# A chunked delta rule: transposes by VectorE replaced by matmuls into PSUM

### What is the reference?

```python
def gated_delta_chunked(q, k, v, g, beta):
    ...
    kb = k * beta[..., None]
    a_mat = jnp.where(strict, jnp.einsum('bhnid,bhnjd->bhnij', kb, k) * decay, 0.0)
    eye = jnp.eye(C, dtype=jnp.float32)
    t_mat = lax.linalg.triangular_solve(a_mat + eye, jnp.broadcast_to(eye, a_mat.shape),
                                        left_side=True, lower=True)
    u = t_mat @ (v * beta[..., None])
    w = t_mat @ (kb * jnp.exp(gc)[..., None])
    ...
    def chunk_step(S, xs):
        u_n, w_n, q_n, intra_n, k_n, gl_n = xs
        v_new = u_n - w_n @ S
        o_n = q_n @ S + intra_n @ v_new
        S = S * jnp.exp(gl_n)[..., None, None] + jnp.einsum('bhcd,bhce->bhde', k_n, v_new)
        return S, o_n
```

### What does the change do?

Transposed powers are no longer made by VectorE `transpose`. `PaT` is turned into `Pa` by a product with the identity (new step 3), and ScalarE copies it out. `PbT` and the second `PaT` are computed as products of their own (an `each4` more in steps 4 and 5), and VectorE copies them from PSUM. `Tm` is made by a product with the identity (new step 8) and a ScalarE copy; later it is kept up to date by its own product (an `each4` more in step 10, four matmuls more in step 12) and a subtraction by VectorE. The counts of the semaphores follow. Five blocks of eight and one of four matmuls are new in each of the 16 turns.

```diff
--- before.py
+++ after.py
@@ -1313,7 +1313,7 @@
 
             def first_inverse(G):
 
-                pool.wait_ge(inv_dve, 15 * G + 1)
+                pool.wait_ge(inv_dve, 13 * G + 1)
                 pool.tensor_tensor(Um[:, :, :], bc(ident_h, 1, 4), PaT[:, :, :], ALU.subtract).then_inc(um_ready, 1)
 
             def decode_pads(G):
@@ -1493,15 +1493,15 @@
                 elif n == 2:
                     act.wait_ge(k_turned, G + 1)
                     nc.scalar.activation(ktok[:, :, :], B[1][:, 0:2 * P], ACT.Copy).then_inc(k_copied, 1)
-                elif n in (4, 5, 6):
-                    dst, bk, k = {4: (Pb, 0, 1), 5: (Pa, 2, 2), 6: (Pb, 1, 4)}[n]
-                    act.wait_ge(inv_pe, 13 * G + k)
+                elif n in (3, 4, 5, 6, 8):
+                    dst, bk, k = {3: (Pa, 3, 1), 4: (Pb, 0, 2), 5: (Pa, 2, 4), 6: (Pb, 1, 7), 8: (Tm, 2, 11)}[n]
+                    act.wait_ge(inv_pe, 19 * G + k)
                     nc.scalar.activation(dst[:, :, :], B[bk][:, 0:2 * P], ACT.Copy).then_inc(inv_act, 1)
                 elif n == 7:
-                    act.wait_ge(inv_pe, 13 * G + 7)
+                    act.wait_ge(inv_pe, 19 * G + 10)
                     nc.scalar.activation(Nm[:, :, :], B[0][:, :], ACT.Copy).then_inc(inv_act, 1)
                 elif n == 14:
-                    act.wait_ge(inv_pe, 13 * G + 13)
+                    act.wait_ge(inv_pe, 19 * G + 19)
                     nc.scalar.activation(UF[0:HP, :, HP:P], B[0][0:HP, 0:2 * P].rearrange("p (m n) -> p m n", m=4),
                                          ACT.Copy, scale=-1.0).then_inc(inv_act, 1)
                 elif n == 16:
@@ -1646,7 +1646,7 @@
                 return lambda m_, b: t[block(b), m_, block(b)]
 
             def step(G, n):
-                inv = lambda s, k: pe.wait_ge(s, (5 if s is inv_act else 15) * G + k)
+                inv = lambda s, k: pe.wait_ge(s, (7 if s is inv_act else 13) * G + k)
                 if n == 0:
                     pe.wait_ge(silu_done, 2 * G + 2)
                     after(pe, outer_dve, 16 * G)
@@ -1672,62 +1672,75 @@
                     for c in range(2):
                         m = nc.tensor.transpose(B[1][:, c * P:(c + 1) * P], qk[:, 1, c * P:(c + 1) * P], ident)
                     m.then_inc(k_turned, 1)
+                elif n == 3:
+                    inv(inv_dve, 1)
+                    pe.wait_ge(v_copied, G + 1)
+                    each4(B[3], half(PaT), lambda m_, b: ident_h[block(b), :]).then_inc(inv_pe, 1)
                 elif n == 4:
 
+                    inv(inv_act, 1)
+                    pe.wait_ge(st_copied, G + 1)
+                    pe.wait_ge(k_copied, G + 1)
+                    each4(B[0], half(PaT), half(Pa)).then_inc(inv_pe, 1)
+                    each4(B[1], half(Pa), half(PaT)).then_inc(inv_pe, 1)
+                elif n == 5:
+                    inv(inv_act, 2)
                     inv(inv_dve, 2)
-                    pe.wait_ge(st_copied, G + 1)
-                    each4(B[0], half(PaT), half(Pa)).then_inc(inv_pe, 1)
-                elif n == 5:
-                    inv(inv_act, 1)
-                    inv(inv_dve, 3)
                     pe.wait_ge(intra_ready, G + 1)
                     pe.wait_ge(um_ready, G + 1)
                     each4(B[2], half(PbT), half(Pb)).then_inc(inv_pe, 1)
+                    each4(B[3], half(Pb), half(PbT)).then_inc(inv_pe, 1)
                     each4(B[0], half(Pb), half(Um)).then_inc(inv_pe, 1)
                 elif n == 6:
-                    inv(inv_act, 2)
+                    inv(inv_act, 3)
+                    inv(inv_dve, 3)
+                    each4(B[1], half(PaT), half(Pa)).then_inc(inv_pe, 1)
                     inv(inv_dve, 4)
-                    pe.wait_ge(k_copied, G + 1)
-                    each4(B[1], half(PaT), half(Pa)).then_inc(inv_pe, 1)
-                    inv(inv_dve, 5)
                     each4(B[2], half(Pa), half(Um)).then_inc(inv_pe, 1)
                 elif n == 7:
-                    inv(inv_act, 3)
-                    inv(inv_dve, 6)
-                    pe.wait_ge(v_copied, G + 1)
+                    inv(inv_act, 4)
+                    inv(inv_dve, 5)
                     each4(B[3], half(Pb), half(Um)).then_inc(inv_pe, 1)
                     for m_ in range(4):
                         m = nc.tensor.transpose(B[0][:, m_ * P:(m_ + 1) * P], NT[:, m_, :], ident)
                     m.then_inc(inv_pe, 1)
+                elif n == 8:
+                    inv(inv_dve, 6)
+                    each4(B[2], half(Um), lambda m_, b: ident_h[block(b), :]).then_inc(inv_pe, 1)
                 elif n == 9:
 
-                    inv(inv_act, 4)
-                    inv(inv_dve, 7)
+                    inv(inv_act, 5)
                     each4(B[1], full(Nm), half(Um)).then_inc(inv_pe, 1)
                 elif n == 10:
-                    inv(inv_dve, 9)
+                    inv(inv_act, 6)
+                    inv(inv_dve, 7)
                     each4(B[2], half(Tm), half(Xm)).then_inc(inv_pe, 1)
+                    each4(B[3], half(Xm), half(Tm)).then_inc(inv_pe, 1)
                 elif n == 11:
-                    inv(inv_dve, 10)
+                    inv(inv_dve, 8)
                     each4(B[0], full(Nm), half(Um)).then_inc(inv_pe, 1)
                 elif n == 12:
-                    inv(inv_dve, 12)
+                    inv(inv_dve, 10)
                     each4(B[1], half(Tm), half(Xm)).then_inc(inv_pe, 1)
+                    for m_ in range(4):
+                        m = nc.tensor.matmul(B[2][block(0), m_ * HP:(m_ + 1) * HP], Xm[block(0), m_, :],
+                                             Tm[block(0), m_, :], start=True, stop=True)
+                    m.then_inc(inv_pe, 1)
                 elif n == 13:
 
-                    inv(inv_dve, 13)
+                    inv(inv_dve, 11)
                     for m_ in range(4):
                         m = nc.tensor.matmul(B[3][block(0), m_ * HP:(m_ + 1) * HP], Nm[block(1), m_, block(0)],
                                              UF[block(1), m_, block(1)], start=True, stop=True)
                     m.then_inc(inv_pe, 1)
                 elif n == 14:
-                    inv(inv_dve, 15)
+                    inv(inv_dve, 13)
                     for m_ in range(4):
                         m = nc.tensor.matmul(B[0][block(0), m_ * HP:(m_ + 1) * HP], Tm[block(0), m_, :],
                                              Xm[block(0), m_, :], start=True, stop=True)
                     m.then_inc(inv_pe, 1)
                 elif n == 15:
-                    inv(inv_act, 5)
+                    inv(inv_act, 7)
                     for h in range(2):
                         m = nc.tensor.matmul(B[1][:, h * P:(h + 1) * P], UF[:, 2 * h, :], vtok[:, h, 0, :],
                                              start=True, stop=True)
@@ -1971,8 +1984,6 @@
                     for b in range(2):
                         m = tt(hm(PaT, b), dg(NT, b), bc(base_h[HP * b:HP * (b + 1), :], 1, 4), ALU.mult)
                     m.then_inc(inv_dve, 1)
-                    dve.wait_ge(inv_dve, 15 * G + 1)
-                    nc.vector.transpose(Pa[:, :, :], PaT[:, :, :]).then_inc(inv_dve, 1)
                     dve.wait_ge(incl_ready, G + 1)
                     tt(hc(intraT[:, :, :]), c2(B[2][:, 2 * P:4 * P]), hc(intraT[:, :, :]), ALU.mult
                        ).then_inc(intra_ready, 1)
@@ -1980,51 +1991,49 @@
                     dve.wait_ge(et_exp, 3 * G + 3)
                     tt(qdec[:, :, :], bc(qk[:, 0, P:2 * P], 1, 2), egR[:, :, :], ALU.mult).then_inc(qdec_ready, 1)
                 elif 4 <= n <= 13 and n != 8:
-                    got = lambda k: dve.wait_ge(inv_pe, 13 * G + k)
-                    own = lambda k: dve.wait_ge(inv_dve, 15 * G + k)
-                    turned = lambda dst, src: nc.vector.transpose(dst[:, :, :], src[:, :, :]).then_inc(inv_dve, 1)
+                    got = lambda k: dve.wait_ge(inv_pe, 19 * G + k)
+                    own = lambda k: dve.wait_ge(inv_dve, 13 * G + k)
                     add = lambda dst, bk, op: tt(dst[:, :, :], dst[:, :, :], m4(B[bk][:, 0:2 * P]), op).then_inc(inv_dve, 1)
                     msk = lambda bk, lv: tt(Xm[:, :, :], m4(B[bk][:, 0:2 * P]), bc(lv, 1, 4), ALU.mult).then_inc(inv_dve, 1)
                     if n == 4:
-                        dve.wait_ge(inv_act, 5 * G + 1)
-                        turned(PbT, Pb)
+                        got(3)
+                        nc.vector.tensor_copy(PbT[:, :, :], m4(B[1][:, 0:2 * P])).then_inc(inv_dve, 1)
                     elif n == 5:
-                        dve.wait_ge(inv_act, 5 * G + 2)
-                        turned(PaT, Pa)
-                        got(3)
+                        got(5)
+                        nc.vector.tensor_copy(PaT[:, :, :], m4(B[3][:, 0:2 * P])).then_inc(inv_dve, 1)
+                        got(6)
                         add(Um, 0, ALU.add)
                     elif n == 6:
```

(33 more changed lines are left out.)

### What did one profiled run look like?

The page is one execution under the profiler, slowest core; times in us unless marked ns, Lnnn a source line. Parts: engine busy times, 40 slices in busy tenths (PEclk is TensorE's granted clock), DMA queues, the critical chain, the costliest instruction groups (busy, mean ns, idle before and its releaser), DMA issues.

```text
span 3091.7 us, 69300 instructions
## 1 busy us (share of the span) xinstructions
PE 2983.7 (97%) x25752; PEld 2887.1 (93%) x25752; DVE 1794.2 (58%) x2838; ACT 1375.2 (44%) x1992; POOL 176.0 (6%) x267
## 2 busy tenths in 40 slices
PE   5899999999998999999999999999999999999998
PEld 3899999999998899999999999988899999999997
DVE  2578677777776545555555444566555555554444
ACT  3445455455454344444444334555454344433333
POOL 0112121121121000000000000000000000000000
PEclk8999999999999999999999999999999999999999
DMA  7555545555555565555555665653355555555654
GB/s 212 159 149 161 157 142 167 156 144 166 158 147 158 160 180 176 183 178 181 179 180 180 179 182 169 198 168 121 110 177 181 180 179 181 178 182 178 181 170 129
DMA packets 514678, 518.88 MB, mean 168 GB/s; under 512 B 30875, under 2 KB 437540, under 8 KB 513892
## 3 DMA queue, kind: packets, MB, share of 16 engines
q1 hardware_dynamic: 505490, 498.85, 54.1%
q0 software_dynamic: 2128, 13.69, 1.4%
q10 hardware_dynamic: 6866, 3.50, 0.4%
HBM read 491.99 MB, written 32.82 MB: 170 GB/s over the span
## 4 chain that ended last, share of the span: by engine, by line
PE 87%; DVE 5%; issue 3%; ACT 2%; DMA 1%; ACTq 0%; DVEq 0%; SPq 0%; POOLq 0%
PE bank L447 26%; PE bank L449 25%; PE bank L448 25%; PE bank L1636 3%; DVE s_dec L2087 1%; DVE w_lo L435 1%; ACT w_hi L428 1%; PE bank L1761 1%; PE bank L1808 0%; PE bank L1663 0%; DMA hcol<-in_dt_bias_dram 0%; PE bank L980 0%; DMA x_res<-x_spill 0%; DVE qk_sq L1936 0%; PE bank L1595 0%
## 5 line engine op out<-in xcount | busy, mean ns | idle before, releaser
L435 DVE TENSOR_TENSOR w_lo<-w_raw,w_hi 128x1024 fp32r<-128x1024 f32 x858 | 1049.0, 1223 | 959.8 <-ACT w_hi L428 959.2
L428 ACT ACTIVATE w_hi<-w_raw 128x1024 fp32r<-128x1024 f32 x858 | 908.3, 1059 | 1407.4 <-PE bank L449 1397.9
L447 PE MATMUL bank<-h_hi,w_hi 128*128 128x264 f32 x4624 | 1359.6, 294 | 20.5 <-DVE w_lo L435 20.5
L448 PE MATMUL bank<-h_lo,w_hi 128*128 128x264 f32 x4624 | 1316.3, 285 | 0.0
L449 PE MATMUL bank<-h_hi,w_lo 128*128 128x264 f32 x4624 | 1315.9, 285 | 0.0
L447 PEld LDWEIGHTS bank<-h_hi,w_hi 128*128 128x128 f32 x4624 | 874.0, 189 | 43.1 <-issue 27.6
L448 PEld LDWEIGHTS bank<-h_lo,w_hi 128*128 128x128 f32 x4624 | 875.8, 189 | 1.8
L449 PEld LDWEIGHTS bank<-h_hi,w_lo 128*128 128x128 f32 x4624 | 873.9, 189 | 0.0
L447 PE MATMUL bank<-a_hi,w_hi 128*128 128x264 f32 x1408 | 401.8, 285 | 5.2 <-DVE w_lo L435 2.6
L448 PE MATMUL bank<-a_lo,w_hi 128*128 128x264 f32 x1408 | 402.8, 286 | 0.0
L449 PE MATMUL bank<-a_hi,w_lo 128*128 128x264 f32 x1408 | 402.0, 286 | 0.0
(11 more groups left out here) (345 smaller groups left out, 2734.0 us busy)
## 6 DMA issues: line engine op xcount, KB each, us to landing
w_raw<-in_w_gate_up_dram SPq DMA_DIRECT2D x704, 256.0 KB, 2.9
w_raw<-in_w_in_a_dram SPq DMA_DIRECT2D x388, 256.0 KB, 3.0
w_raw<-in_w_down_dram SPq DMA_DIRECT2D x352, 256.0 KB, 3.1
w_raw<-in_w_out_a_dram SPq DMA_DIRECT2D x128, 256.0 KB, 3.1
w_raw<-in_w_q_b_dram SPq DMA_DIRECT2D x64, 256.0 KB, 3.2
w_raw<-in_w_o_b_dram SPq DMA_DIRECT2D x64, 256.0 KB, 3.1
s_dec<-in_state_delta_dram SPq DMA_DIRECT2D x30, 512.0 KB, 5.4
out_dram<-s_dec SPq DMA_DIRECT2D x28, 512.0 KB, 4.7
```

The lines of the kernel that those rows point to most:

```text
L428: nc.scalar.activation(w_hi[:, s % SPL, :], w_raw[:, s, :], ACT.Copy).then_inc(hi_ready, 1)
L435: ops.tensor_tensor(w_lo[:, s % SPL, :], w_raw[:, s, :], w_hi[:, s % SPL, :].bitcast(F32), ALU.subtract).then_inc(lo_ready, 1)
L447: nc.tensor.matmul(bank[bk][:, 0:T], wh, xh, start=first, stop=False)
L448: nc.tensor.matmul(bank[bk][:, 0:T], wh, xl, start=False, stop=False)
```

### How long did it take before?

| | before |
|---|---|
| time, median of 3 runs | 3089.67 us (3088.17 to 3093.59) |
| profiled execution: its time, its span | 3093.59 us, 3091.7 us |
| mean granted TensorE clock | 0.986 |
| TensorE (PE) busy | 2983.7 us, 97% |
| VectorE (DVE) busy | 1794.2 us, 58% |
| ScalarE (ACT) busy | 1375.2 us, 44% |
| share of PE in the chain that ended last | 87% |

### What was predicted before the run?

TensorE was taken to bound the stage; the new blocks add 3.2 us a turn, 51 us over 16 turns, less about 11 us of the wait for `Xm`: 3089.67 + 51 - 11 = 3130 us, range 3119 to 3142 us.

### Did it help?

The edit cost 1.4% of the run time.

The changed kernel takes 3133.01 us (median of four runs; 3131.51 to 3133.88) against 3089.81 us (four runs; 3088.17 to 3093.59) for the kernel before: 43.2 us more, ratio 1.0138, 95% interval 1.012 to 1.0155. It is slower by 1.4%, well clear of the spread of the runs. The prediction was 3130 us, range 3119 to 3142 us.

The account below looks back on a forecast made before the run.

Parts of the forecast that it names:

- worth nothing: VectorE's saved transposes: a few operations a turn off the path, no TensorE wait on a transpose, so no gain by itself.
- What was given back: Step 10, wait for `Xm`: new step 8 delays TensorE's arrival by 0.70 us, swallowing about 11 of 12.1 us.
- No new wait from the copies: New copies: 0.6 us or more before their readers come, by estimate, so no new wait of size.
- The price of a block that stands alone: Steps 3 and 8: each lone block of eight small matmuls between weight matmuls costs 0.70 us, two a turn.
- The price of an appended block: Steps 4, 5 and 10: each block appended to another costs 0.51 us, three a turn.
- The price of the four matmuls in step 12: Step 12: half a block, taken as 0.25 us a turn.
- a way in which the time might have ended on the other side: Small blocks at half price and all waits of rows 1 removed would give 3074 us; chance of faster 0.03.
- Its first half: TensorE's small blocks overlap with weight matmuls to half their price (25 us).
- its second: Shorter VectorE work removes all TensorE waits of rows 1 (41 us).

### Why the prediction came out right, with three terms mis-sized

**The cause.** The changed kernel is slower because TensorE, which sets the pace of the 16 turns (in the kernel before it was busy for 846 of the 870 us from 130 to 1000 us), got 44 small matmuls more in each of them. With only these matmuls added to the kernel before, their results unread and every VectorE transpose still in place, the time was 3134.15 us, ratio 1.0131; the whole change gave 3133.01 us, ratio 1.0138. Over the same 15 turns the two grew from 859.8 us to 900.1 and 900.3 us. So the copies that the changed kernel adds and the transposes that it saves come to 0.2 us in sum. No run takes the transposes away alone; that they were worth nothing is read from the trace of the kernel before. No wait of TensorE stood on a transpose, and those transposes (445 ns each for 128x256) ran while TensorE worked on weight tiles. Its one wait in the inverse was for `Xm` (12.1 us in all), a product that VectorE masks for step 10 of a turn, and ahead of it VectorE had time to spare: it made the last transpose and then stood idle for 2.76 us, until ScalarE gave it work.

```profile
716.84 0.45 DVE L1985 STREAM_TRANSPOSE Tm<-Um 128x256 f32<-128x256 f32 x1
720.05 0.48 DVE L1918 SCALAR_TENSOR_TENSOR cacc<-craw,convw,cacc 128x256 f32<-128x256 f32 x1 [2.76 <-ACT cacc L1438]
```

The Trainium skill's page "VectorE: DVE Perf Modes", section "Rules for kernel authors", calls the VectorE transpose the fastest for 32x32 blocks within a bank, and TensorE the choice for 128x128 where a result in PSUM will do. This trace agrees for the small blocks: 445 ns off the path against 0.82 us of the busiest engine for a product with the identity that stands alone.

**What was given back: right.** The prediction said that the new step 8, a product with the identity ahead of weight chunk 4, would swallow most of the wait for `Xm` at step 10, 11 of 12.1 us, as the chain to `Xm` starts ahead of step 8. In the changed kernel the wait has left the list, and step 10 starts 0.34 us after the weight matmul before it instead of 1.12 us: 0.78 us a turn, 11.7 us in the 15 turns that had the wait. With one block of eight matmuls added at step 8 and nothing else, the kernel before took 3092.92 us against 3090.88 us (ratio 1.0006, interval 0.9995 to 1.0017) and the wait fell to 0.2 us; with the same block at step 3 instead, ahead of that chain, the wait stayed at 12.1 us and the time rose to 3108.34 us (ratio 1.0051, 1.0032 to 1.007). Equal work cost nothing in one place and its full price in the other.

**No new wait from the copies: right.** The prediction gave the copies out of PSUM 0.6 us or more before their readers come. In the changed kernel's trace the copy of `PbT` ends 1.12 us ahead of its reader (739.83 against 740.95 in one turn), no wait for a copy shows among TensorE's waits, and the kernel with all new matmuls and no copy was no faster (3134.15 us).

**The price of a block that stands alone: too low.** A block is eight 64x64 matmuls of f32; two of the five new ones stand alone between weight matmuls. The prediction took 0.70 us for each: from the last weight matmul before the block to the first after it are 0.82 us, less the ordinary 0.12 us. The second one after it is late too, 0.23 us behind the first instead of 0.12 us. The trace of the kernel before has this as well, from 708.43 to 708.66 us, one line behind those that the prediction read:

```profile
708.66 0.29 PE L448 MATMUL bank<-h_lo,w_hi 128*128 128x264 f32 x1
```

With one such block a turn (at step 3) 15 turns took 872.1 us instead of 859.8 us, 0.82 us a turn. Two blocks in 16 turns: 3.8 us missed.

**The price of an appended block: a little too high.** For the three blocks that join another one the prediction took the distance between the starts of two blocks, 0.51 us. The distances from the first block to the weight matmul behind the group are 0.61, 1.08 and 1.54 us for one, two and three blocks, so each adds 0.47 us: 1.9 us too much for three blocks in 16 turns.

**The price of the four matmuls in step 12: half of what it was.** The prediction halved a block's price, 0.25 us, as if cost went by the count. A block of eight alternates between the upper and the lower 64 partitions; these four all lie on the upper half. With four alternating matmuls appended to one step of the kernel before and four on the upper half to another, the first cost 0.24 us and the second 0.47 us, as much as eight. In 16 turns that is 3.5 us. The trace of the kernel before already held the answer: step 13, four matmuls on one half, lasts 0.60 us to the next weight matmul (729.67 to 730.27), and a block of eight 0.61 us (707.82 to 708.43).

```profile
729.67 0.68 PE L1720 MATMUL bank<-NT,Nm 64*64 64x64 f32 x8
730.27 0.39 PE L447 MATMUL bank<-h_hi,w_hi 128*128 128x264 f32 x1
```

The Trainium skill's page "TensorEngine Tiling (Array Packing)", section "Tiling Modes", splits the array into four independent tiles of 64x64; the 0.24 against 0.47 us agree with that.

**The sum again.** 2 x 0.82 + 3 x 0.47 + 0.47 = 3.52 us a turn, less 0.78 us, is 2.74 us; the trace gives 2.70 us a turn (859.8 to 900.3 us over 15 turns). The mechanism was right, but that 3130 us came so close to 3133.01 us is in part luck: two prices were 3.8 and 3.5 us too low, and the third was 1.9 us too high and made up for some of it. The prediction also named a way in which the time might have ended on the other side. Its first half, small blocks that overlap with weight matmuls to half their price, is refuted by the block at step 3, which was paid in full; its second, that shorter VectorE work takes away TensorE's waits for VectorE, did not come either, as the largest of them, for the low part of the weights, went only from 29.1 to 28.7 us.

### What carries over to other kernels?

Before work moves from an engine with slack to the one that sets the end, ask which wait of that engine falls on the work; if none does, the whole price of the new instructions is the result, less what they fill of waits that come after them. Read the price of an inserted group up to where the old spacing returns, not only to the first instruction behind it. Price small matmuls by the tiles of the array that they keep busy: four on one half cost here as much as eight on two.

### What did the runs show of the hardware beyond what was expected?

A group of 64x64 matmuls between 128x128 ones has a price of entering and leaving: the first block costs 0.82 us and each further one 0.47 us, so some 0.35 us a group goes to entering and leaving. Part of it shows only on the second weight matmul behind the group (0.23 us instead of 0.12 us).

The two kinds differ in type too: the small products are f32, the weight matmuls fp32r. The trace of the kernel before shows that the type alone does not bring the price, as f32 work of the full 128x128 shape stands between the same weight matmuls without it. Here are two f32 transposes (step 2 of a turn), from the weight matmul ahead of them to the second one behind:

```profile
704.46 0.28 PE L449 MATMUL bank<-h_hi,w_lo 128*128 128x264 f32 x1
704.58 0.38 PE L1673 MATMUL bank<-masks,qk 128*128 128x128 f32 x2
...
704.92 0.29 PE L448 MATMUL bank<-h_lo,w_hi 128*128 128x264 f32 x1
```

That is 0.46 us, and with four such transposes (step 0, from 699.78 to 700.46) it is 0.68 us. So each takes 0.11 us, and the 0.24 us that are left are the ordinary distance of two weight matmuls. f32 products do the same: step 1 has four of them ahead of four transposes and takes 1.57 us (701.67 to 703.24). The products take 0.89 us of it, up to the start of the transposes, and the transposes 0.44 us, which leaves 0.24 us again. What 64x64 products in fp32r would cost was not tried.
